# Projection of u k by k over eight PSUM banks, and past SSM states from a table of powers

### What is the reference?

```
h = rms_norm(x, norm1_g)
proj = h @ w_in                        # 2048 x 6400: u 1024, q 1024, k 128, v 128, gates 2 x 2048
y_a = s5_mixer(u, ...)                 # 64 groups of 16 channels, 64 complex states each:
                                       # h_t = a * h_(t-1) + B u_t; y = Re(C h) + d*u; gelu; GLU with w_glu
y_b = sink_window_attention(q, k, v)   # 16 heads, 64 queries on 128 keys
merged = sigmoid(ga) * (y_a @ w_a) + sigmoid(gb) * (y_b @ w_b)
x = x + merged @ w_o
h2 = rms_norm(x, norm2_g)
x = x + (silu(h2 @ w_gate) * (h2 @ w_up)) @ w_down    # 2048 -> 5632 -> 2048
return rms_norm(x, normf_g)
```

### What does the change do?

The u stage comes first and alone. For each of the 16 K tiles, that tile of x and that row block of w_u are loaded (three buffers), split in high and low parts by ScalarE and VectorE, and multiplied into eight PSUM banks at once: four token tiles by two halves of the channels, with tokens on the partitions. The same loop computes the squares for the norm, and VectorE builds a table of 128 powers of a. Ring units load beside it, one for each K tile, into 14 slots. Then ScalarE evicts the banks, scaled, to SBUF, and the past states come from matmuls of the turned power table with u for tiles of 128 tokens, times B on VectorE, joined by `join`. Five of the 14 slots are lent to tiles of this stage when their first unit is done, and come back later, with three more.

```diff
+POS = 129
-ORDER = ["high0", "low0", "x", "factors", "u0", "high1", "low1", "u1", "squares", "high2", "pads", "q0:0-1", "ssq", "low2",
...
+ORDER = ["kv", "u_turn", "b_turn", "q0:0-2", "bu0", "q0:2-4", "bu1", "q1:0-1", "turn q0", "bu2", "q1:1-2", "bu3", "q1:2-4",
+         "g0:0-1", "turn q1", "tab0", "scan0 1-3", "g0:1-2", "past0", "tab1", "g0:2-3", "scan0 3-5", "past1", "tab2",
+         "g0:3-4", "past2", "tab3", "g1:0-1", "turn g0", "past3", "scan0 5-8", "bias", "g1:1-2", "join0", "g1:2-3", "bu4",
+         "entry0", "g1:3-4", "bu5", "g2:0-1", "turn g1", "fix0 3-5", "tab4", "g2:1-2", "bu6", "past4", "tab5", "g2:2-3",
+         "fix0 5-8", "bu7", "past5", "tab6", "g2:3-4", "g3:0-1", "turn g2", "past6", "tab7", "g3:1-2", "past7", "scan1 1-4",
+         "g3:2-4", "scores", "g4:0-1", "turn g3", "exps", "scan1 4-6", "g4:1-2", "probs", "g4:2-3", "values", "yb",
+         "scan1 6-8", "g4:3-4", "join1", "entry1", "g5:0-1", "turn g4", "fix1 3-5", "skip", "g5:1-3", "fix1 5-8", "y0",
+         "g5:3-4", "g6:0-1", "turn g5", "y1", "g6:1-4", "g7:0-1", "turn g6", "g7:1-4", "b0:0-1", "turn g7", "b0:1-2",
...
+FIRST = 14
+LENT = (2, 5, 8, 11, 13)
+for _step, _ring, _slots in (("past7", 9, (5, 14)), ("scan1 1-4", 11, (16,)), ("turn g6", 12, (2, 11, 13)), ("turn g7", 15, (15,)),
+                             ("turn o0", 16, (8,))):
+    GROWS[BEGUN[_step] + _ring] = _slots
...
+            for k in range(KT):
+                if k >= 3:
+
+                    sp.wait_ge(k_done, k - 2)
+                sp.dma_start(xk[k % 3][:, TOK:], x_t[:, k, 0:T - TOK]).then_inc(xk_here[k % 3], 16)
+                sp.dma_start(xk[k % 3][:, 0:TOK], x_t[:, k, T - TOK:]).then_inc(xk_here[k % 3], 16)
+                sp.dma_start(wk[k % 3][:, :, :], weights["u"][:, :, P * k:P * k + P].rearrange("c p n -> p c n")
+                             ).then_inc(wk_here[k % 3], 16)
...
+                if k >= 2:
+                    load(k - 2)
+            for u in range(FIRST, len(UNITS)):
+                load(u)
...
-                    for s in range(L):
-                        pool.dma_start(u2[ct % 2][GC * s:GC * s + GC, :, :],
-                                       u_s[ct, :, L - 1 - s, :].rearrange("(j c) m -> c j m", c=GC)
-                                       ).then_inc(u2_here[ct % 2], 16)
...
+            # on ScalarE, for each k
+                run(xk_hi[k % 2][:, :], xk[k % 3][:, :], ACT.Copy, scale=vecs[:, k:k + 1]).then_inc(xhi_ready, 1)
...
+                run(wk_hi[k % 2][:, :], wk[k % 3][:, :, :].rearrange("p c n -> p (c n)"), ACT.Copy).then_inc(whi_ready, 1)
...
+                run((sq_one if k else sq_all)[:, :], xk[k % 3][:, :], ACT.Square).then_inc(sqk_ready, 1)
...
+            # on VectorE
+            for k in range(KT):
+                dve.wait_ge(whi_ready, k + 1)
+                v.tensor_tensor(wk_lo[k % 3][:, :], wk[k % 3][:, :, :].rearrange("p c n -> p (c n)"),
+                                wk_hi[k % 2][:, :].bitcast(F32), ALU.subtract).then_inc(wlo_ready, 1)
...
+                v.scalar_tensor_tensor(xk_lo[k % 3][:, :], xk[k % 3][:, :], vecs[:, k:k + 1],
+                                       xk_hi[k % 2][:, :].bitcast(F32), ALU.mult, ALU.subtract).then_inc(xlo_ready, 1)
+                if k == 1:
+                    parameters()
+                for level in LEVELS.get(k, ()):
+                    double(*level)
...
+            # on TensorE
+                if k < KT - 1:
+                    for i in range(len(TILES)):
+                        u_part(i, k, True, True, start=k == 0)
+                    pe.wait_ge(wlo_ready, k + 1)
+                    for i in range(len(TILES)):
+                        u_part(i, k, True, False)
+                    pe.wait_ge(xlo_ready, k + 1)
+                    for i in range(len(TILES)):
+                        ins = u_part(i, k, False, True)
+                    ins.then_inc(k_done, 1)
...
+                elif step.startswith("past"):
...
+                                ins = mm(out_[64 * h:64 * h + 64, n0:n0 + QT * GC], v_t[ct % 2][:, g, r, 64 * h:64 * h + 64],
+                                         u_past[ct // 4][:, :, c0:c0 + GC], start=True, stop=True)
```

More of the change, by code:

```diff
@@ L191, in build @@
[L191 to L200, removed]
@@ L232, in build @@
[L232 to L236, removed]
+        ring = [at(f"ring{i}", [P, UNIT], kb) for i, kb in enumerate(PLACES)]
+        power = at("power", [P, GP, 2, POS], 112)
+        xk = [at(f"xk{i}", [P, T], 144.5 + 6 * i) for i in range(3)]
+        xk_lo = [at(f"xk_lo{i}", [P, T], 144.5 + 6 * i, F32R) for i in range(3)]
+        wk = [at(f"wk{i}", [P, HT, P], 146.5 + 6 * i) for i in range(3)]
@@ new lines, in build @@
+        past = at("past", [P, GP, 2, QT], 206.5)
+        u_bd = [at("u_bd0", [P, GT, TOK], 200.5), at("u_bd1", [P, GT, TOK], 173)]
+        own = [at("own0", [P, L, MO, 2 * HP], 16), at("own1", [P, L, MO, 2 * HP], 104)]
+        v_t = [at(f"v_t{i}", [P, GT, 2, P], 40 + 4 * i) for i in range(2)]
+        gate_t = at("gate_t", [P, 2 * KT, TOK], 64)
+        prods = at("prods", [P, GT, 2 * QT, 2, GC], 88)
+        b_tmp = at("b_tmp", [P, 8 * TOK], 92)
+        bias = at("bias", [P, PAIRS, KEYS], 112)
@@ new lines, in build @@
+        score = at("score", [P, PAIRS, KEYS], 116)
+        prob = at("prob", [P, PAIRS, KEYS], 120)
+        prob_t = at("prob_t", [P, PAIRS, P], 124)
+        c_pad = at("c_pad", [P, 2, GP, 2 * GC], 128.25)
+        yb = at("yb", [P, HT, TOK], 136.25)
+        y_v = at("y_v", [P, HT, TOK], 138.25)
+        g_v = at("g_v", [P, HT, TOK], 140.25)
+        zz = at("zz", [P, HT, TOK], 142.25)
+        gb = at("gb", [P, KT, TOK], 112)
+        mrg = at("mrg", [P, KT, TOK], 116)
+        ya = at("ya", [P, HT, TOK], 120)
@@ L237, in build @@
+        x_own = at("x_own", [P, KT, TOK], 122)
+        sq = at("sq", [P, KT, TOK], 128.25)
+        xo = at("xo", [P, KT, TOK], 132.25)
+        m_t = at("m_t", [P, FT, TOK], 144.5)
+        x1 = at("x1", [P, KT, TOK], 156.5)
+        xg2 = at("xg2", [P, KT, TOK], 160.5)
+        s_a = at("s_a", [P, 4, TOK], 169.5)
+        s_b = at("s_b", [P, 4, TOK], 170.5)
+        s_c = at("s_c", [P, 4, TOK], 171.5)
+        sum_sq = at("sum_sq", [P, TOK], 173)
+        r2 = at("r2", [P, 2, TOK], 173.25)
         half = vecs[:, 3 * KT + HT:]
@@ new lines, in _, with spread @@
+            pool.wait_ge(tile_done, len(TILES))
+            v.memset(u_past[1][0:TOK, 0, :], 0.0).then_inc(zeroed, 1)
+            def spread(h):
+                gs = slice(HP * h, HP * h + HP)
+                for r in range(2):
+                    cols = slice(HP * r, HP * r + HP)
+                    for q in range(2):
+                        sign = -1.0 if q and r else 1.0
+                        v.tensor_scalar(a_dup[:, h, 0:8, q, cols],
+                                        power[:, gs, q, POS - 9:POS - 1].rearrange("p g e -> p e g")[:, ::-1, :],
+                                        sign, None, ALU.mult).then_inc(dup_ready, 1)
+                        v.tensor_scalar(a_dup[:, h, 8:9, q, cols],
+                                        power[:, gs, q, 0:1].rearrange("p g e -> p e g"),
+                                        sign, None, ALU.mult).then_inc(dup_ready, 1)
@@ new lines, in _ @@
+            for step in ORDER:
+                if step == "kv":
+                    pool.wait_ge(kv_done, 1)
+                    pool.dma_start(k_dup[64:P, 0, :], k_dup[0:64, 0, :]).then_inc(k_here, 16)
+                    pool.dma_start(k_dup[0:64, 1, :], k_dup[64:P, 1, :]).then_inc(k_here, 16)
+                elif step.startswith("bu"):
+                    ct = int(step[-1])
+                    if ct == 0:
+                        pool.wait_ge(ut_ready, 1)
+                        pool.wait_ge(mask_ready, 1)
+                    elif ct >= 2:
+                        pool.wait_ge(bu_done, ct - 1)
+                    v.tensor_tensor(u_bd[ct % 2][:, :, :], u_turned[:, ct:ct + 1, :].to_broadcast([P, GT, TOK]),
+                                    mask[:, :].unsqueeze(2).to_broadcast([P, GT, TOK]), ALU.mult).then_inc(bd_ready, 1)
+                    if ct in (1, 3):
+                        pool.wait_ge(power_ready, 1)
+                        spread(ct // 2)
+                elif step.startswith("fix") and step.endswith("3-5"):
+                    h = int(step[3])
@@ new lines, in _ @@
+            act.wait_ge(tile_done, 1)
+            act.wait_ge(power_ready, 1)
+            run(u_past[0][:, TILES[0][0], :], u_bank[0][:, :], ACT.Copy).then_inc(u_out, 1)
+            act.wait_ge(var_ready, 1)
+            run(rs[:, 0:P + 6], rs[:, 0:P + 6], ACT.Sqrt).then_inc(root_ready, 1)
+            act.wait_ge(rs_ready, 1)
+            for i, (j, n) in enumerate(TILES):
+                if i == 0:
+                    continue
+                act.wait_ge(tile_done, i + 1)
+                if j == 0:
+                    act.wait_ge(zeroed, 1 + n)
```

(173 more changed lines are left out.)

681 lines of the change are left out of this document (212 added, 469 removed), and 17 rows, old and new, of the table ORDER.

### Where does the old version spend its time?

The page is one execution under the profiler, slowest core; times in us unless marked ns, Lnnn a source line. Parts: engine busy times, 40 slices in busy tenths (PEclk is TensorE's granted clock), DMA queues, the critical chain, the costliest instruction groups (busy, mean ns, idle before and its releaser), DMA issues.

```text
span 796.9 us, 7325 instructions; the slowest of 8 cores (777.1 to 796.9 us)
## 1 busy us (share of the span) xinstructions
PE 606.3 (76%) x2941; PEld 259.0 (33%) x2941; DVE 250.2 (31%) x462; ACT 122.4 (15%) x194; POOL 115.4 (14%) x178
## 2 busy tenths in 40 slices
PE   3969999999999296889876666666676767767665
PEld 2827676454555143223221211111121221211111
DVE  5944642738397895321101001010010110000002
ACT  5831230312201211111200000000000000000001
POOL 4987420202062141000000000000000000000000
PEclk9989988888888588999999999999999989999998
DMA  8883686979888799999999999999999999999993
GB/s 249 312 268 96 194 247 198 310 254 307 259 280 268 231 333 337 330 339 341 348 337 331 343 343 343 331 338 346 334 343 338 329 341 339 342 340 336 341 334 136
DMA packets 37713, 240.30 MB, mean 302 GB/s; under 512 B 5392, under 2 KB 7568, under 8 KB 9776
## 3 DMA queue, kind: packets, MB, share of 16 engines
q1 hardware_dynamic: 33408, 233.85, 87.4%
q0 software_dynamic: 2256, 2.43, 1.9%
q10 hardware_dynamic: 2016, 3.56, 1.4%
HBM read 237.39 MB, written 2.36 MB: 301 GB/s over the span
## 4 chain that ended last, share of the span: by engine, by line
DMA 55%; PE 33%; DVE 3%; POOL 3%; ACT 3%; issue 2%; SPq 1%; ACTq 0%; DVEq 0%; POOLq 0%
DMA ring<-w_G 17%; DMA ring<-w_d 17%; DMA ring<-w_U 16%; PE acc L936 16%; PE side L969 3%; PE side L976 3%; PE side L977 3%; DMA ring<-w_o 3%; DMA xin<-x_t 2%; PE turn L1104 2%; PE side L1028 1%; PE side L1017 1%; PE side L1006 1%; PE side L1086 1%; ACT g_sb L500 1%
## 5 line engine op out<-in xcount | busy, mean ns | idle before, releaser
L936 PE MATMUL acc<-ring,xg 128*64 128x512 f32 x1024 | 260.6, 636 | 83.6 <-DMA ring<-w_U 41.0
L650 DVE TENSOR_REDUCE s_a<-turn 128x256 f32<-128x512 f32 x40 | 27.7, 692 | 409.3 <-PE turn L1104 409.2
L936 PEld LDWEIGHTS acc<-ring,xg 128*64 128x64 f32 x1024 | 67.9, 142 | 238.9 <-issue 128.7
L936 PE MATMUL acc<-ring,m_t 128*64 128x512 f32 x352 | 87.1, 621 | 42.3 <-DMA ring<-w_d 41.0
L969 PE MATMUL side<-xg_hi,w_hi 128*128 128x512 f32 x128 | 56.7, 447 | 16.0 <-ACT xg_hi L517 13.4
L500 ACT ACTIVATE g_sb<-acc,col 128x512 f32<-128x512 f32 x32 | 22.0, 687 | 274.1 <-PE acc L936 207.7
L936 PEld LDWEIGHTS acc<-ring,m_t 128*64 128x64 f32 x352 | 22.6, 140 | 103.9 <-DMA ring<-w_d 67.7
L976 PE MATMUL side<-xg_hi,ring_lo 128*128 128x512 f32 x128 | 54.3, 424 | 0.0
L977 PE MATMUL side<-xg_lo,w_hi 128*128 128x512 f32 x128 | 54.3, 424 | 0.0
L437 POOL DMA_DIRECT2D u<-u_s x64 | 33.7, 534 | 136.0 <-DMA u_s<-u_p 117.9
L1104 PE MATMUL turn<-ident,g_sb 128*128 128x128 f32 x200 | 34.8, 300 | 5.4 <-ACT g_sb L500 5.2
(11 more groups left out here) (181 smaller groups left out, 500.3 us busy)
## 6 DMA issues: line engine op xcount, KB each, us to landing
ring<-w_G SPq DMA_DIRECT2D x44, 1024.0 KB, 34.1
ring<-w_U SPq DMA_DIRECT2D x44, 1024.0 KB, 33.2
ring<-w_d SPq DMA_DIRECT2D x43, 1024.0 KB, 33.6
ring<-w_g SPq DMA_DIRECT2D x32, 1024.0 KB, 9.8
ring<-w_o SPq DMA_DIRECT2D x16, 1024.0 KB, 24.5
ring<-w_u SPq DMA_DIRECT2D x8, 1024.0 KB, 8.2
ring<-w_q SPq DMA_DIRECT2D x8, 1024.0 KB, 10.6
ring<-w_b SPq DMA_DIRECT2D x8, 1024.0 KB, 10.8
```

The costliest lines, as they stand in the source:

```text
L650: v.tensor_reduce(out, turn[nb % 2][:, :].rearrange("p (n h t) -> p n t h", h=2, t=TOK), AX.X, ALU.add).then_inc(summed, 1)
L936: ins = mm(acc[nb % 2][rows, :], still[job[0]][:, k, :], w[:, j, :], start=k < 2, stop=k >= kt - 2)
```

### How long did it take before?

| what | value |
|---|---|
| time, 3 runs | 805.32 us median, 787.49 to 806.25 |
| span of the profiled execution, slowest core | 796.9 us |
| spans of the eight cores | 777.1 to 796.9 us |
| PE, DVE, ACT, POOL busy | 606.3, 250.2, 122.4, 115.4 us |
| DMA moved | 240.30 MB, mean 302 GB/s |
| chain that ended last | DMA 55%, PE 33%, DVE 3%, POOL 3%, ACT 3% |

### Did it help?

The edit cost 2.8% of the run time.

| | before | after |
|---|---|---|
| time, executions compared | 787.49 us | 808.57, 809.63, 811.18 us |
| span of the profiled execution, slowest core | 796.9 us | 807.8 us |
| DMA moved | 240.30 MB, 302 GB/s | 236.63 MB, 293 GB/s |
| PE, DVE, POOL busy | 606.3, 250.2, 115.4 us | 585.3, 235.9, 95.2 us |

The ratio is 1.028, with a 95% interval of 1.0239 to 1.032: slower. In some executions the cores of one die show a lower granted clock and the time is longer, and the ratios leave these out, here three of the four of before and one of the four of after (the medians of all four, 805.05 and 810.4 us, so lie closer together). That leaves one execution of before here; beside the experiments it was timed again, 787.2 to 794.1 us in 14 executions compared, with a median of 789.7. The 809.6 us of the changed kernel are 1.025 of that.

The account below looks back on a forecast made before the run. TensorE bounds the kernel to about 325 us, then the weight stream at 340 GB/s; 215 us to past7 + 553 for 188 MB + 12 = 780 us. With part of a full-clock chance (758): 775 us, range 750 to 802.

Parts of the forecast that it names:

- The stream sets the end once it runs at its full rate, and TensorE's arrival at past7 sets when that is: Whole kernel: the end is set by bytes in when the weight stream last pauses, plus the rest at 340 GB/s.
- A K step takes 6.8 us, the u stage ends at 117 us: u stage: 24 matmuls beside 5.2 us of DMA, taken as 6.8 us a step; 8 + 16 x 6.8 = 117 us.
- From there to past7, 98 us: u stage's end to past7: 22 weight blocks at 2.26 us, kv 8, some 40 of other work, small waits.
- 188 MB at 340 GB/s and no pause after past7: 565 us with the tail: From 215 us to the end: the remaining 188 MB take 553 us at 340 GB/s, plus 12 us.
- It paused again until 280 us, which the new one need not: Up to 280 us: the weight stream of the kernel before paused again, the new one need not; no separate size given.
- The nine slots then stay the limit: Slower case: with a k step of 9 us, nine units ahead of TensorE stay the stream's limit; end 815 us.
- The strongest way to slower: staging that doesn't keep up, 9 us a step, 815 us: u stage: staging of x and w_u in three buffers falls behind; slower by over 2% was given 0.15.

### Why was the prediction wrong?

The prediction said: 780 us from a sum, 775 with a chance of full clock, most likely faster. Measured were 808.6 to 811.2 us, 2.8% above the kernel before. The main cause of the loss: the change puts all of u's matmuls in front, where at most 14 units of weights may be loaded ahead, and then lets only nine units go round until TensorE has done past7, the last of the eight steps of past states; and TensorE came there late, since it stood in three places that the change itself made. From 120 to 220 us the weights so came at 186 GB/s on core 1, where the kernel before had 307. With two of these waits taken away together (12.9 us behind fix0, GpSimd's correction of the scan; 10 of 12 us behind VectorE in the u stage, by setting its power table to zero and spreading GpSimd's work on B over eight steps, with the past states left out of the result) the kernel took 1.0008 of the kernel before (0.997 to 1.0047); with the first alone 1.0135, with the second alone 1.0089. The third place is the landing of w_u: with w_u in 4 KB pieces in place of 512 B, one execution took 799.87 us. Step by step:

- *The stream sets the end once it runs at its full rate, and TensorE's arrival at past7 sets when that is.* Right in the main. Over seven variants of the kernel the span followed that arrival: 30.2 us for 25.9 on one core, 23.4 for 18.6 in the means of eight cores. It is not the whole price: with three ring slots fewer until past7 the bytes that were missing did not all come back as time (below).
- *A K step takes 6.8 us, the u stage ends at 117 us.* Too short: it ended at 128.7 us. TensorE waited 27.3 us in it: 12.2 for VectorE (which had 3.8 us of doubling the power table in each of seven steps, more where GpSimd worked beside it, and GpSimd had 12.4 us of work on B in one piece), 15.1 for ScalarE's copy behind the landing of w_u. The sum had priced the DMA by bytes, "rather more" for 512 B pieces, and left out the work of the other engines. With w_u in 4 KB pieces the stage ended at 119.7 us in one execution. Core 1 was the latest core here; in the mean of eight cores the stage ended at 125.4 us, and at 118.9 with the 4 KB pieces.
- *From there to past7, 98 us.* It was 93 us, though 12.9 of them were a stand before bu6: the mean granted clock was 0.93 and a unit cost 1.87 us and not the 2.26 assumed. (The terms given, 49.7, 8 and some 40 us, already make 98, with nothing for the small waits; taken as 40 pieces of 1.2 us they would make 106.) The stand itself was not foreseen; it can be read in the list of steps, where GpSimd has fix0 ahead of bu6 while it waits for VectorE. With fix0 moved behind bu7 on GpSimd alone past7 came 10.5 us earlier (8.6 in the mean of eight cores).
- *188 MB at 340 GB/s and no pause after past7: 565 us with the tail.* This is the step with the largest error in the sum: from 222 us it took 586. 189.4 MB were left and not 188 (4 us); the stream ran at 336 to 337 GB/s on core 1 (6 us); up to 279 us, where TensorE first waits for it, it had 314 (some 4 us); and the 2.8 MB after 780 us took 15 us, 6 more than at full rate.
- *"It paused again until 280 us, which the new one need not."* By the numbers of core 1 this step turned the sign. The row of GB/s was that of a core whose granted clock was 0.81 from 120 to 260 us, core 4:

```profile
120.00:260.00 140.00, 138.41 (x662) 73.84 (x661) 83.72 (x163) 26.03 (x36) 28.12 (x43) 0.81 0.84 268
```

  On core 1, at 1.00, the kernel before streamed at 307 GB/s from 120 to 220 us, at 298 from 220 to 280, had 97.2 MB in at 340 us and ended at 777.1 us. The pauses that the change should have saved were hardly there. The span and the median read beforehand were 797 and 805 us, where the executions of before that are compared took 787 to 794. Even the forecast's own sum of 780 us was worth 1% only.
- *"The nine slots then stay the limit."* They matter less than the sum has it, by which every unit missing at past7 costs its 3.1 us. With six slots in place of nine, 3.1 MB fewer were in at 340 us on core 1, but the span was 4.7 us longer and not 9.4, and its u stage, which the edit leaves alone, had already ended 3.2 us later. The intervals of the two times beside the kernel before overlap (1.0266 to 1.0332 and 1.0239 to 1.032). Why the missing bytes cost so little stays open.
- *The strongest way to slower: staging that doesn't keep up, 9 us a step, 815 us.* That is what happened, in kind: 7.5 us a step on core 1, which is a third of the way from 6.8 to 9, and 810 us with the stand on GpSimd added.

### What carries over to other kernels?

Where a stream of weights is the floor, work without weights is better spread between the units, as the kernel before has it: gathered in one stage it lets the stream idle for all that exceeds the ring (1 GB/s from 120 to 132 us here), and the full slots don't carry over to the slow stretch behind. Before moving a helper's step, read each engine's own program for a step that waits on another engine ahead of one that doesn't: one such pair cost TensorE 12.9 us, and without it the kernel took 800.9 us and not 809.6. And take the rate of the kernel before from a core whose granted clock is full (1.00 here, where the slowest core had 0.81), and read one core of one execution with care: the eight cores of the changed kernel came to past7 7 us apart.

### What did the runs show of the hardware?

VectorE and GpSimd slowed each other in the u stage: the same operation of the power table (128x1024) took 1.21 us where it started at 70.01 us, with GpSimd idle, and 2.08 us where it started at 46.96 us, beside GpSimd's operations on B; and GpSimd's sum of squares (128x512) took 1.26 to 2.10 us. By the Trainium skill, "SBUF — State Buffer", section "SBUF: two separate sides", a VectorE operation with two SBUF inputs and a GpSimd operation that reads SBUF share one pair of ports, held by one of them for its whole instruction. These rows agree in kind. Not every overlap stretches both: at 61.63 us the operation of the power table took 1.21 us, and only GpSimd's beside it (128x128) was long, 2.09 us, where its shortest took 0.60.

512 KB in 512 B pieces, beside a 1 MB unit for each K tile, kept ScalarE waiting 24.5 us in the mean of eight cores, in 4 KB pieces 9.7. By the Trainium skill, "DMA: Bandwidth & Descriptors", section "Why small descriptors are slow (HBM only)", each packet carries a fixed cost; these traces agree in kind, with about 6.5 us of the u stage for 16384 pieces of w_u, one execution of each.

The stream of 1 MB units ended with a fade over 15 us on core 1 at a share down to 0.09 of the 16 DMA engines, and ran at 334 to 337 GB/s from 340 to 740 us on the eight cores, where the kernel before had 339 to 340. No run here tells why.
